# Norm sums by groups of 128 tokens, root and reciprocal on 128x128, and a down product that waits by tile

## The diff under test

Each group of 128 tokens gets its own sum, on 32 partitions of the bank, in 128 columns: four products, each into another group of 32 output rows. Root and reciprocal work on (T/4) x 128. Products with a column of the identity, spread over 128 columns, carry one row of each group to all partitions, in bank 5, and VectorE reads the factor from there. In the norm behind a product, ScalarE squares a tile before it copies it, and the last tile's squares go to TensorE without being added on VectorE. The down product waits for each gated tile as it comes to it. The output is transposed tile by tile behind the last additions, one of its four copies is VectorE's, and it is stored in four parts.

```diff
+        SPREAD_BANK = 5
...
-            for t in range(LAT // P):
-                sp.wait_ge(out_copied, 2 * t + 2)
-                sp.dma_start(out[0, t * P:(t + 1) * P, :], Y_ffn[:, 2 * t:2 * t + 2, :].rearrange("p a b -> p (a b)"))\
-                    .then_inc(out_stored, 16)
-            sp.wait_ge(out_stored, 16 * (LAT // P))
+            for g in range(2):
+                for t in range(LAT // P):
+                    sp.wait_ge(out_copied[2 * t + g], 1)
+                    sp.dma_start(out[0, t * P:(t + 1) * P, g * 4 * P:(g + 1) * 4 * P], Y_ffn[:, 2 * t + g, :]).then_inc(out_stored, 16)
+            sp.wait_ge(out_stored, 32 * (LAT // P))
...
             def mean_root(T, need, ready, need_count):
 
                 act.wait_ge(need, need_count)
-                nc.scalar.activation(rstd[:, 0:T], bank[7][:, 0:T], ACT.Sqrt, bias=eps_col[:], scale=1.0 / DM)\
+                rows = 32 * T // P
+                nc.scalar.activation(rstd[0:rows, 0:P], bank[7][0:rows, 0:P], ACT.Sqrt, bias=eps_col[0:rows], scale=1.0 / DM)\
                     .then_inc(ready, 1)
...
             def post_tile(dst, z, t, b, T):
 
+                if t >= 2:
+                    act.wait_ge(post["ysq_added"], (KT - 1) * z + t - 1)
+                nc.scalar.activation(tmp_a[b][:, 0:T], bank[4 + b][:, 0:T], ACT.Square).then_inc(post["ysq_ready"], 1)
                 nc.scalar.activation(dst[:, t, 0:T], bank[4 + b][:, 0:T], ACT.Copy).then_inc(post["y_ready"], 1)
-                wait(act, post["ysq_added"], KT * z + t - 1)
-                nc.scalar.activation(tmp_a[b][:, 0:T], bank[4 + b][:, 0:T], ACT.Square).then_inc(post["ysq_ready"], 1)
...
+            for n, (g, t) in enumerate(((0, 0), (0, 1), (1, 0))):
+                act.wait_ge(out_turned, n + 1)
+                nc.scalar.activation(Y_ffn[:, 2 * t + g, :], bank[2 * t + g][:], ACT.Copy).then_inc(out_copied[2 * t + g], 1)
...
-            def invert(need, need_count, ready, ready_count, T):
+            def invert(need, need_count, ready, T):
                 dve.wait_ge(need, need_count)
-                nc.vector.reciprocal(rstd[:, 0:T], rstd[:, 0:T]).then_inc(ready, 1)
-                dve.wait_ge(ready, ready_count)
+                rows = 32 * T // P
+                nc.vector.reciprocal(rstd[0:rows, 0:P], rstd[0:rows, 0:P]).then_inc(ready, 1)
...
-                    nc.vector.tensor_tensor(tmp_b[k % 2][:, 0:T], H[:, k, 0:T], rstd[:, 0:T], ALU.mult)\
+                    nc.vector.tensor_tensor(tmp_b[k % 2][:, 0:T], H[:, k, 0:T], bank[SPREAD_BANK][:, 0:T], ALU.mult)\
...
             def add_squares(z, t, b, T, first):
+
+                if t == KT - 1:
+                    return
                 dve.wait_ge(post["ysq_ready"], KT * z + t + 1)
                 if first:
                     ins = nc.vector.tensor_copy(sq_sum[:, 0:T], tmp_a[b][:, 0:T])
                 else:
-                    dve.wait_ge(post["ysq_added"], KT * z + t)
+                    dve.wait_ge(post["ysq_added"], (KT - 1) * z + t)
                     ins = nc.vector.tensor_tensor(sq_sum[:, 0:T], sq_sum[:, 0:T], tmp_a[b][:, 0:T], ALU.add)
...
-                invert(post["ss_rms"], z + 1, post["ss_rstd"], z + 1, T)
+                invert(post["ss_rms"], z + 1, post["ss_rstd"], T)
                 dve.wait_ge(mod_done, MODS_BEFORE_POST[z])
+                dve.wait_ge(post["ss_spread"], z + 1)
...
-                    nc.vector.tensor_tensor(tmp_b[k % 2][:, 0:T], Y[:, k, 0:T], rstd[:, 0:T], ALU.mult)\
+                    nc.vector.tensor_tensor(tmp_b[k % 2][:, 0:T], Y[:, k, 0:T], bank[SPREAD_BANK][:, 0:T], ALU.mult)\
...
+            dve.wait_ge(out_turned, 4)
+            nc.vector.tensor_copy(Y_ffn[:, 3, :], bank[3][:]).then_inc(out_copied[3], 1)
...
+            def token_sums(squares, T, first, last):
+
+                for g in range(T // P):
+                    ins = nc.tensor.matmul(bank[7][32 * g:32 * g + 32, 0:P], ones[:].to_broadcast([P, 32]), squares[:, g * P:(g + 1) * P],
+                                           start=first, stop=last)
+                return ins
+
+            def spread_rows(T):
+
+                for g in range(T // P):
+                    ins = nc.tensor.matmul(bank[SPREAD_BANK][:, g * P:(g + 1) * P], ident[0:32 * T // P, 32 * g:32 * g + 1].to_broadcast([32 * T // P, P]),
+                                           rstd[0:32 * T // P, 0:P], start=True, stop=True)
+                return ins
+
             def norm_in(z, T):
                 for k in range(KT):
                     pe.wait_ge(norm["sq_ready"], KT * z + k + 1)
-                    nc.tensor.matmul(bank[7][:, 0:T], ones[:].to_broadcast([P, P]), tmp_a[k % 2][:, 0:T], start=(k == 0), stop=(k == KT - 1))\
-                        .then_inc(norm["sq_used"], 1)
+                    token_sums(tmp_a[k % 2], T, k == 0, k == KT - 1).then_inc(norm["sq_used"], 1)
+                pe.wait_ge(norm["rstd_ready"], z + 1)
+                spread_rows(T).then_inc(norm["rstd_spread"], 1)
...
             def sum_squares(z, T):
-                pe.wait_ge(post["ysq_added"], KT * z + KT)
-                nc.tensor.matmul(bank[7][:, 0:T], ones[:].to_broadcast([P, P]), sq_sum[:, 0:T], start=True, stop=True).then_inc(post["ss_done"], 1)
+                pe.wait_ge(post["ysq_added"], (KT - 1) * (z + 1))
+                token_sums(sq_sum, T, True, False)
+                pe.wait_ge(post["ysq_ready"], KT * z + KT)
+                token_sums(tmp_a[(KT - 1) % 2], T, False, True).then_inc(post["ss_done"], 1)
+                pe.wait_ge(post["ss_rstd"], z + 1)
+                spread_rows(T).then_inc(post["ss_spread"], 1)
 
             def down(layer, q, g, z, T):
                 n0 = first_unit[f"dn{q}", layer]
-                pe.wait_ge(gated["ht_ready"], FT * g + FT)
                 half = FT // 2
 
                 def body(i):
                     for t in range(2):
-                        wait(pe, post["ysq_ready"], KT * z + 2 * i + t - 1)
+                        wait(pe, post["y_ready"], KT * z + 2 * i + t - 1)
                         for j in range(2):
                             s = begin(n0 + 2 * t + j, i, 2)
                             for k in range(half):
                                 f = j * half + k
+                                if i + t == 0:
+                                    pe.wait_ge(gated["ht_ready"], FT * g + f + 1)
                                 last = products(bank[4 + t][:, 0:T], tile_of(w_hi[s], 0, k), tile_of(w_lo[s], 0, k),
...
-            pe.wait_ge(post["h_added"], KT * 3 * DEPTH)
-            for t in range(LAT // P):
-                for g in range(2):
-                    for cc in range(4):
-                        last = nc.tensor.transpose(bank[2 * t + g][:, cc * P:(cc + 1) * P], H[:, 4 * g + cc, t * P:(t + 1) * P], ident[:])
-                    last.then_inc(out_turned, 1)
+            for g in range(2):
+                for cc in range(4):
+                    pe.wait_ge(post["h_added"], KT * (3 * DEPTH - 1) + 4 * g + cc + 1)
+                    for t in range(LAT // P):
+                        ins = nc.tensor.transpose(bank[2 * t + g][:, cc * P:(cc + 1) * P], H[:, 4 * g + cc, t * P:(t + 1) * P], ident[:])
+                        if cc == 3:
+                            ins.then_inc(out_turned, 1)
```

More of the change, by code:

```diff
@@ L255, in hybrid_block_kernel @@
         (c_loaded, x_loaded, ones_ready, eps_ready, rows_cleared, rows_loaded, c_silu, c_turned, c_ready, x_turned, x_copied,
-         rows_turned, vec_ready, out_turned, out_copied, out_stored, mix_cleared, mix_loaded) = (
+         rows_turned, vec_ready, out_turned, out_stored, mix_cleared, mix_loaded) = (
             sem(n) for n in ("c_loaded", "x_loaded", "ones_ready", "eps_ready", "rows_cleared", "rows_loaded", "c_silu",
                              "c_turned", "c_ready", "x_turned", "x_copied", "rows_turned", "vec_ready",
-                             "out_turned", "out_copied", "out_stored", "mix_cleared", "mix_loaded"))
-        NORM = ("sq_ready", "sq_used", "rms_ready", "rstd_ready", "scaled", "moded", "uhi_ready", "u_ready")
+                             "out_turned", "out_stored", "mix_cleared", "mix_loaded"))
+        out_copied = [sem(f"out_copied{t}") for t in range(2 * LAT // P)]
+        NORM = ("sq_ready", "sq_used", "rms_ready", "rstd_ready", "rstd_spread", "scaled", "moded", "uhi_ready", "u_ready")
         GATED = ("silu_ready", "prod_ready", "hthi_ready", "ht_ready")
-        POST = ("y_ready", "ysq_ready", "ysq_added", "ss_done", "ss_rms", "ss_rstd", "y_scaled", "h_added")
+        POST = ("y_ready", "ysq_ready", "ysq_added", "ss_done", "ss_rms", "ss_rstd", "ss_spread", "y_scaled", "h_added")
         MIX = ("proj_ready", "tile_done", "v_turned", "v_ready", "vm_ready", "rot_done", "rope_step", "score", "max_step",
@@ L953, in _ @@
                 down(layer, 1, z + 2, T)
-            for t in range(LAT // P):
-                for g in range(2):
-                    act.wait_ge(out_turned, 2 * t + g + 1)
```

(15 more changed lines are left out.)

## What the kernel has to compute

```python
def rms_norm(x, g):
    xf = x.astype(jnp.float32)
    y = xf * lax.rsqrt(jnp.mean(xf * xf, axis=-1, keepdims=True) + EPS)
    return (y * g.astype(jnp.float32)).astype(x.dtype)

def modulate(x, g, shift, scale):
    return rms_norm(x, g) * (1.0 + scale) + shift

def swiglu(u, wg, wu, wd):
    return (jax.nn.silu(u @ wg) * (u @ wu)) @ wd

def ffn_sublayer(x, shift, scale, gate, g_pre, g_post, wg, wu, wd):
    y = swiglu(modulate(x, g_pre, shift, scale), wg, wu, wd)
    return x + FFN_RES * gate * rms_norm(y, g_post)
...
        y, yc = token_mixing(modulate(h, g[2], mod[:, 3], mod[:, 4]), modulate(hc, g[2], modc[3], modc[4]), rope,
...
        h = h + mod[:, 5] * rms_norm(y, g[3])
```

## Where the time went without the edit

| | |
|---|---|
| time, median of 3 | 2053.55 us (2052.95 to 2056.22) |
| profiled execution | 2068.31 us, span 2066.5 us |
| granted TensorE clock, mean | 0.953 of full speed |
| TensorE busy | 1891.9 us (92% of the span) |
| VectorE busy | 1144.1 us (55%) |
| ScalarE busy | 757.2 us (37%) |
| norm sums in the norms on the way in (L1598) | 53.5 us busy, 96 records |
| chain that ended last | PE 9%, DVE 2%, DMA 1%, ACT 1% |

### Profiler output for the unedited kernel

How to read it: one execution, slowest core, us unless ns; L and a number is a source line. 1 busy time by engine, 2 the same in 40 slices (tenths; PEclk the granted TensorE clock), 3 DMA queues, 4 the chain that set the end, 5 groups by cost and what they waited for, 6 DMA issues and landing times. The chain is left out here.

```text
span 2066.5 us, 24876 instructions
## 1 busy us (share of the span) xinstructions
PE 1891.9 (92%) x10077; PEld 1524.5 (74%) x10077; DVE 1144.1 (55%) x1667; ACT 757.2 (37%) x1100; POOL 243.7 (12%) x327
## 2 busy tenths in 40 slices
PE   4899999978998986999999969999999699879997
PEld 2688877855786664878878848787787388769996
DVE  1687732245756646777532268775222776765544
ACT  3423222235535434322222252322222555644433
POOL 4011110011631000111010001110000152000000
PEclk8899999998999898999999989999999899989998
DMA  8366654342322022566643316665234243035653
GB/s 289 90 186 193 180 154 152 98 104 44 79 57 67 11 62 61 163 188 179 183 148 108 110 42 184 182 192 155 70 98 111 62 100 84 12 102 164 184 161 105
DMA packets 366178, 254.00 MB, mean 123 GB/s; under 512 B 30578, under 2 KB 343244, under 8 KB 366064
## 3 DMA queue, kind: packets, MB, share of 16 engines
q1 hardware_dynamic: 345360, 182.97, 32.2%
q0 software_dynamic: 20704, 69.44, 10.5%
HBM read 251.30 MB, written 1.07 MB: 122 GB/s over the span
## 5 line engine op out<-in xcount | busy, mean ns | idle before, releaser
L322 PE MATMUL bank<-u_hi,w_hi 128*128 128x512 f32 (+2 forms) x1872 | 690.8, 369 | 47.1 <-DVE u_lo L981 38.2
L323 PE MATMUL bank<-u_lo,w_hi 128*128 128x512 f32 (+2 forms) x1872 | 682.2, 364 | 0.0
L324 PE MATMUL bank<-u_hi,w_lo 128*128 128x512 f32 (+2 forms) x1872 | 682.0, 364 | 0.0
L306 DVE TENSOR_TENSOR w_lo<-raw,w_hi 128x2048 fp32r<-128x2048 f32 (+2 forms) x182 | 373.0, 2049 | 267.8 <-ACT w_hi L298 267.6
L322 PEld LDWEIGHTS bank<-u_hi,w_hi 128*128 128x128 f32 (+1 forms) x1872 | 357.1, 191 | 131.1 <-issue 70.6
L324 PEld LDWEIGHTS bank<-u_hi,w_lo 128*128 128x128 f32 (+1 forms) x1872 | 356.6, 190 | 57.3 <-issue 1.1
L323 PEld LDWEIGHTS bank<-u_lo,w_hi 128*128 128x128 f32 (+1 forms) x1872 | 357.4, 191 | 54.0 <-issue 0.7
L298 ACT ACTIVATE w_hi<-raw 128x2048 fp32r<-128x2048 f32 (+2 forms) x182 | 311.6, 1712 | 172.5 <-PE bank L324 143.8
L322 PE MATMUL bank<-ht_hi,w_hi 128*128 128x512 f32 (+1 forms) x704 | 258.0, 367 | 8.7 <-DVE ht_lo L1037 8.3
L323 PE MATMUL bank<-ht_lo,w_hi 128*128 128x512 f32 (+1 forms) x704 | 256.7, 365 | 0.0
L324 PE MATMUL bank<-ht_hi,w_lo 128*128 128x512 f32 (+1 forms) x704 | 256.5, 364 | 0.0
(11 more groups left out here) (239 smaller groups left out, 1535.8 us busy)
## 6 DMA issues: line engine op xcount, KB each, us to landing
ada_slot<-in_ada_w_dram POOLq DMA_DIRECT2D x128, 512.0 KB, 4.6
raw<-in_ffn_wg_dram SPq DMA_DIRECT2D x88, 512.0 KB, 4.7
raw<-in_ffn_wu_dram SPq DMA_DIRECT2D x88, 512.0 KB, 6.1
raw<-in_ffn_wd_dram SPq DMA_DIRECT2D x64, 384.0 KB, 3.6
raw<-in_ffn_wd_dram SPq DMA_DIRECT2D x64, 320.0 KB, 4.1
raw<-in_w_in_dram SPq DMA_DIRECT2D x32, 512.0 KB, 4.2
ada_first<-in_ada_w_dram SPq DMA_DIRECT2D x4, 2048.0 KB, 21.0
raw<-in_w_in_dram SPq DMA_DIRECT2D x16, 256.0 KB, 4.4
```

The source lines that it names most:

```text
L306: nc.vector.tensor_tensor(w_lo[s][:, 0:size], raw[s][:, 0:size], w_hi[s][:, 0:size].bitcast(F32), ALU.subtract).then_inc(lo_ready[s], 1)
L322: nc.tensor.matmul(acc, wh, xh, start=first, stop=False)
L323: nc.tensor.matmul(acc, wh, xl, start=False, stop=False)
L324: return nc.tensor.matmul(acc, wl, xh, start=False, stop=last)
```

## Forecast, written ahead of the run

The prediction took TensorE's matmuls to bound the kernel, with gains where TensorE idles: norms 10 us, down products 7.5 us and the end 3 us, summing to 20.5 us, so 2033 us, with a range of 2025 to 2042.

## Measured

New time over old: 0.9856, so faster.

The changed kernel takes 2028.9 us (median of 4 runs, 2023.41 to 2032.06), the kernel before 2054.89 us (median of 4, 2052.95 to 2056.75). The ratio is 0.9856, with a 95% interval of 0.9825 to 0.9887: about 30 us less, between 23 and 36; by the two medians it is 26 us. The prediction was 2033 us, with a range of 2025 to 2042. It had the direction and the range, but not all the sizes.

The account below looks back on a forecast made before the run.

Parts of the forecast that it names:

- That TensorE's idle stretches are where time can be won: Whole span: bound by TensorE's matmuls; the change acts where TensorE idles, at norms, down-product starts and the end, 20.5 us.
- The norms, said to give 10 us: Norms between stages: four wide post-norms at about 1.4 us and four wide norms on the way in at about 1.1 us.
- The prediction's prices: Each wide norm: reciprocal 2.4 us less, root from 0.69 to about 0.3 us, spread with hop 2.0 us more.
- at most 0.65 us for each of four: Wide post-norms: squaring ahead of the copy starts the root at most 0.65 us sooner, being limited by its table load.
- The narrow norms were said to give nothing: Three norms on 256 columns: the spread takes the 0.8 us the reciprocal gives, so no gain.
- That the earlier square helps little, as the root waits for its table load: Post-norms: the table load starts only after square and copy; 0.65 us at most when wide, nothing on 256 columns.
- The down product, said to give 7.5 us: Start of each down product: waiting by tile removes four waits, 8.3 us in all, less perhaps 1 us for loads.
- The 1 us for the loads: Down products: perhaps 1 us of the removed waits is lost again where the weight loads bind.
- The end, said to give 3 us: Output's end: two transposes and one copy remain after the last addition, about 1.3 us, instead of sixteen transposes; 3 us less.
- The strongest way to the other side: Norms and down products: slow-clock sums and spread cost some 4 us per norm, down products wait for weights; about 2060 us.
- its second half: Down products, in the strongest way to the other side: they wait for weights instead of for gated tiles.

## Looking back

### Why the prediction was right, and where its terms were not

**The measured outcome and its main causes.** The change took about 30 us of 2055 (ratio 0.9856, 0.9825 to 0.9887; 26 us by the medians). Two parts of it carry most of this in nearly equal shares: with the wait for all 22 gated tiles put back the kernel took 2042.4 us, with the wide norms (sums, root and reciprocal) put back 2041.59 us, with both 2053.62 us, and a kernel that differs from the changed one only in the order of copy and square and in how the last squares are added took 2030.23 us beside them. So the down product's wait by tile is worth 12.2 us, the narrow norms 11.4 us, both 23.4 us, each give or take some 7 to 9 us by the intervals. The traces have the same sizes: 11.7 us in the three wide down parts, 12.6 us at the four wide boundaries between parts. The output's end gives 3.1 us in the traces, from 7.43 to 4.33 us behind the last addition.

**That TensorE's idle stretches are where time can be won: right, but not the whole.** In the two profiled executions TensorE's busy time fell from 1891.9 to 1875.6 us, while its share stayed at 92% of the span. Only 4.3 us of this are products of the weights. The sums of squares of the norms went from 59.5 to 34.1 us, and the spread brought 19.1 us. So the gain lies between the parts, but there it is shorter work of TensorE as well as less idle time.

**The norms, said to give 10 us: the reciprocal, the root and the spread were priced rightly, the shorter sums were left out.** In the traces the boundaries, each from the last product of a part to the first of the next, lost 14.7 us at the four wide ones (512 columns) and 1.5 us at the narrow one (256); putting the wide norms back gave back 12.6 and 1.4 us of that. The 14.7 us fall into three shares.

- Reciprocal and root, less the spread (the products that carry the factor to all partitions), gave 5.9 us in the eight wide norms of the boundaries. The prediction's prices (2.4 us less for the reciprocal, some 0.35 us less for the root, 2.0 us for the spread) make about 6. The reciprocal was expected at 0.95 us on 128 columns and measured at 0.945. Half of the 3.67 us that the sixteen transposes took is 1.84 us and not 1.7, but 2.0 us with the hop held: from the reciprocal's end to the first scaling it was 1.32 us in three of the four norms behind a product and 2.23 us in the fourth and in the four that open a part.
- The sums of squares in the norm that opens a part gave 4.9 us, 1.2 us for each wide boundary. **This is the step that failed: the sum of the prediction has no term for them.** Four products of 128 columns, each into its own 32 output rows, started some 10 ns apart and took 0.66 us together at half clock, where one product of 512 columns took 1.12 us at full clock. With wide sums ScalarE also had to wait for TensorE to free the tile of squares (at the first boundary 0.76 and 0.23 us ahead of the last two squares, against 0.32 us in all with narrow sums). The prediction put about 1.1 us on each norm that opens a part, where its own prices make 0.8; the other 0.3 us has no source and covers a quarter of this.
- From the last product to the root it gave 3.9 us, where the prediction had at most 0.65 us for each of four, 2.6 us. At the three feed-forward parts it was 0.6 to 0.8 us, and there the narrow sum alone or the new order alone is enough for it: 2.82 us with either, 3.45 or 3.59 us with neither. Behind the first mixing part it was 1.9 us.

The narrow norms were said to give nothing and gave 1.5 us: the root came 0.9 us sooner behind the last product, the second root 1.0 us sooner behind the first, and the spread took 0.4 us of it back.

**That the earlier square helps little, as the root waits for its table load: right for the feed-forward parts, not for the mixing parts.** The table load took 1.28 us, and the root began 0.02 us behind its end. The Trainium skill, "ScalarE: Activation LUTs", section "What ACT_TABLE_LOAD costs", states about 1283 ns for the load and a further 1380 ns of drain; the trace agrees with the load and shows no such drain: the load began 0.02 us behind the end of the copy ahead of it, and the root 0.02 us behind the load. The order put back alone made no measurable difference to the time. But behind the mixing parts no table is loaded ahead of the root, and there the root came 1.2 us later (first part) and 0.6 us later (second) with the old order.

**The down product, said to give 7.5 us: the waits were right, a term for the clock was missed.** The prediction took the four waits of 8.3 us less 1 us for the weight loads. The wait cost more than its length. Behind 7 of the 12 starts with an empty wait (three traces: the kernel before 2, the wait put back 3, both parts put back 2) a stretch of 3.4 us at half clock followed, 1.2 of the 2.4 GHz, and cost another 1.6 to 1.7 us in a wide part. It came behind all three idle stretches of 2.8 us and behind 4 of the 9 of 1.8 us. Behind the 16 starts with the wait by tile, in four traces, there was none. With nine unused products put into the wait, the first down product just as late, there was none behind 4. That speaks for TensorE's idleness as the cause, and not the place in the kernel; four starts leave a chance of 3% for luck, and the times of the filled and of the empty wait (2037.46 and 2042.4 us) have intervals that overlap. With the wait put back, the three wide down parts were 3.5, 3.5 and 4.7 us longer, 11.7 us in all, of which 4.9 us are half-clock products; with the filled wait they were 7.1 us longer. "TensorE: Matmul & The Clock Gate" of the Trainium skill, section "Part 1: The HAM clock gate", has TensorE fall from 2.4 to 1.2 GHz after idle time and come back with sustained work; the traces agree in both levels and in the direction; here the fall followed gaps as short as 1.8 us, and not every time.

The 1 us for the loads was about right. In the narrow down part TensorE waited 0.2, 2.4 and 1.7 us for split weights in the three traces with the empty wait, and 3.6, 3.0, 0.6 and 1.8 us in the four with the wait by tile. So the part's length, from the last gate product to its last product, hardly differs between the traces of before and after (67.99 and 67.95 us), but over all seven it is 67.99 to 69.29 us with the empty wait and 64.54 to 67.95 us with the wait by tile, on average 2.1 us less.

**The end, said to give 3 us: right**, at 3.1 us.

**What was left out of the sum.** In the two profiled executions the first product of the feed-forward part came 4.3 us sooner. That is not the change: with the wait by tile alone, norms as before, it came at 60.18 us as well, and with the wide norms put back at 65.70 us in one trace and at 60.24 us in another. It goes with the half-clock stretches ahead of it: the longest was 37.5 us long where the product came at 65.70 us, 23.9 us at 64.45, 17.1 us at 62.59, and 13.7 us or less where it came at about 60.2.

**The strongest way to the other side** was a spread of 4 us for each of eleven norms, and for the sums in four groups, with down products that wait for weights. No spread took over 2.08 us, the four products of a sum overlapped, and of its second half only the narrow down part showed anything, 0.6 to 3.6 us of waits for weights. As the terms missed (the sums, the clock behind the wait) both lie on the side of a gain, the time came out under the 2033 us and not over it.

### What to carry to other kernels

Price an idle gap of TensorE by its length and by what the clock does behind it: look at the granted clock in the first few microseconds after the gap, in more than one execution, since the fall comes only sometimes. A statistic that is the same on all partitions is worth packing before a slow per-column operation such as the reciprocal, as the spread cost less than the reciprocal saved (2.4 us) even at half clock (2.23 us with its hops). Price the spread at half clock, as 27 of 32 were wholly or partly at it, and count what the packing does to the sums ahead of it as well. Where the first product of a long chain waits for a whole set of tiles, wait for each, but expect less in parts where TensorE then waits for weights instead.

### What the runs showed of the hardware that was not expected

- TensorE's clock fell to half behind 7 of 12 idle gaps of 1.8 to 2.8 us, for 3.4 us each time: behind 3 of 3 gaps of 2.8 us and 4 of 9 gaps of 1.8 us. With 2.2 us of unused products in the gap it stayed at full in 4 of 4.
- The same stretch in the middle of the first mixing part, untouched by any of the edits, took 104.2 to 105.0 us in four of the eight traces and 95.7 to 97.5 us in the other four. The longest stretch at half clock inside it was 20.5 us long in all four of the first group and 6.8 us in all four of the second. Both groups hold kernels with narrow and with wide norms. That alone is 8 us, as much as the runs of one kernel differ, and it is why single executions of this kernel can't be compared by their totals.
- Four float32 products of 128 columns, each into its own 32 output rows, took 0.42 us together at full clock and 0.66 us at half clock. One product of 512 columns into 128 rows took 1.12 us at full clock.
- VectorE's pass over two operands took the same 0.69 us on 512 columns whether the factor lay in SBUF or in the bank.
- The reciprocal took 0.945, 1.752 and 3.353 us on 128, 256 and 512 columns: about 6.3 ns for each further column, against about 1.3 ns for a column of a pass of two operands.
